# Giving every expert of a mixture-of-experts layer a slot count in plain float32: four turns of 64 slots and four of 96

### What is the reference?

```
logits = ht @ router_w + router_b            # 256 x 8
top_val, top_idx = top_k(logits, 2)
combine = sum(one_hot(top_idx) * softmax(top_val)[..., None], axis=1)
for e in range(8):                            # w_gate[e], w_up[e]: 1024 x 3584, w_down[e]: 3584 x 1024
    out = out + combine[:, e:e+1] * (silu(ht @ w_gate[e]) * (ht @ w_up[e])) @ w_down[e]
```

### Which lines change?

`KINDS` becomes

| turn | 0 | 1 | 2 | 3 | 4 | 5 | 6 | 7 |
|---|---|---|---|---|---|---|---|---|
| before | three | half | three | three | half | full | three | half |
| after | half | three | three | half | three | three | half | half |

So expert 0 (62 tokens) is worked with 64 slots in place of 96, and the largest expert (91 tokens) with 96 slots in float32 in place of 128 in float32r; the other six keep their kinds. Kind `full` is left in the extra passes only. Turn 0 is now of kind `half`, and it gets a gather of its own, written straight into the layout that `half_wide` reads, with two copies by ScalarE and no transposes; the counters of the other `half` turns shift by one. In `half_expert`, TensorE waits ahead of `turn_slots` until the first stretch's hidden values are made, and turn 0 doesn't wait for an earlier turn's additions.

```
-KINDS = ("three", "half", "three", "three", "half", "full", "three", "half")
+KINDS = ("half", "three", "three", "half", "three", "three", "half", "half")
...
-            take(places[0])
+            for h in range(2):
+                s.wait_ge(first_gathered, h + 1)
+                s.activation(xs[:, :, 64 * h:64 * h + 64], bank[(7, 3)[h]][:, 0:256].rearrange("p (j n) -> p j n", n=64),
+                             ACT.Copy).then_inc(first_x, 1)
...
-            take(places[0])
+            pe.wait_ge(disp_ready, 2)
+            for h in range(2):
+                for c in range(4):
+                    for t in range(TT):
+                        d = 4 * h + c
+                        mm = pe.matmul(bank[(7, 3)[h]][:, c * 64:c * 64 + 64], normed[:, t, d * P:(d + 1) * P],
+                                       disp[:, t, 0:64], start=(t == 0), stop=(t == TT - 1))
+                mm.then_inc(first_gathered, 1)
...
-            def half_wide(p, at, sc, b):
+            def half_wide(p, at, sc, b, first=False):
...
+                    if first and k * g % 4 == 0:
+                        pe.wait_ge(first_x, k * g // 4 + 1)
...
-                    pe.wait_ge(half_x, p.half + 1)
+                    pe.wait_ge(half_x, p.half)
                     half_wide(p, gate_at, 0, 0)
...
-            first_wide(places[0])
+            half_wide(places[0], gate_at, 0, 0, first=True)
...
                     if sc == 1:
-                        pe.wait_ge(added, p.turn * 4)
+                        pe.wait_ge(half_hid, p.step(1))
+                        if p.turn:
+                            pe.wait_ge(added, p.turn * 4)
                         turn_slots(p)
```

More of the change, by code:

```diff
@@ L434, in build_trunk @@
         half_turned = sem("half_turned")
+        first_gathered = sem("first_gathered")
+        first_x = sem("first_x")
         half_x = sem("half_x")
@@ L930, in gathered_copy @@
             def gathered_copy(p):
-                s.wait_ge(half_taken, p.half + 1)
+                s.wait_ge(half_taken, p.half)
                 s.activation(xg, bank[7][:, :], ACT.Copy).then_inc(half_copied, 1)
@@ L1367, in turn_rows @@
             def turn_rows(p):
-                pe.wait_ge(half_copied, p.half + 1)
+                pe.wait_ge(half_copied, p.half)
                 for j in range(4):
@@ L2031, in gathered_x @@
             def gathered_x(p):
-                d.wait_ge(half_turned, p.half + 1)
+                d.wait_ge(half_turned, p.half)
                 d.tensor_copy(xs.rearrange("p j n -> p (j n)"), bank[1][:, :]).then_inc(half_x, 1)
```

### What did one profiled run look like?

How to read it: one execution, slowest core, us unless ns; L and a number is a source line. 1 busy time by engine, 2 the same in 40 slices (tenths; PEclk the granted TensorE clock), 3 DMA queues, 4 the chain that set the end, 5 groups by cost and what they waited for, 6 DMA issues and landing times.

```text
span 1302.4 us, 22071 instructions
## 1 busy us (share of the span) xinstructions
PE 1278.1 (98%) x9683; PEld 799.5 (61%) x9683; DVE 434.0 (33%) x643; ACT 356.2 (27%) x540; POOL 40.3 (3%) x72
## 2 busy tenths in 40 slices
PE   8999999999999999999999999999999999999997
PEld 8879999989888544534444544453358886445333
DVE  5976544565576200010000001001049993100100
ACT  6455444446334100100000010000047882000000
POOL 6500000010000000000000000000000000000000
PEclk9999999999999999999999999999999999999999
DMA  8398556653324499999999999999999999999996
GB/s 277 126 318 279 181 192 194 188 168 130 130 98 145 173 367 391 379 413 408 410 412 408 409 411 401 374 385 412 407 411 408 407 403 409 409 369 381 412 407 258
DMA packets 139153, 418.75 MB, mean 322 GB/s; under 512 B 9201, under 2 KB 48809, under 8 KB 128297
## 3 DMA queue, kind: packets, MB, share of 16 engines
q1 hardware_dynamic: 138824, 416.72, 83.6%
q10 hardware_dynamic: 224, 0.54, 0.1%
HBM read 416.19 MB, written 1.05 MB: 320 GB/s over the span
## 4 chain that ended last, share of the span: by engine, by line
PE 85%; DMA 5%; DVE 5%; ACT 2%; SPq 2%; issue 1%; DVEq 0%; ACTq 0%
PE bank L1451 22%; PE bank L1619 11%; PE bank L1065 10%; PE bank L1066 10%; PE bank L1067 10%; PE bank L1419 10%; PE bank L1551 3%; DMA ring<-in_moe_w_gate 2%; DMA ring<-in_moe_w_up 1%; DMA ring<-in_moe_w_down 1%; DVE arena L525 1%; PE bank L1382 1%; DVE wlo L553 1%; ACT whi L547 1%; PE bank L1597 1%
## 5 line engine op out<-in xcount | busy, mean ns | idle before, releaser
L1451 PE MATMUL bank<-ring,arena 128*32 128x256 f32 (+3 forms) x3072 | 300.7, 416 | 0.9 <-DMA ring<-in_moe_w_gate 0.6
L553 DVE TENSOR_TENSOR wlo<-ring,whi 128x1024 fp32r<-128x1024 f32 x202 | 247.8, 1245 | 103.1 <-ACT whi L547 101.2
L547 ACT ACTIVATE whi<-ring 128x1024 fp32r<-128x1024 f32 x202 | 211.6, 1059 | 97.2 <-PE bank L1067 86.3
L1451 PEld LDWEIGHTS bank<-ring,arena 128*32 128x32 f32 (+1 forms) x3072 | 132.8, 119 | 157.2 <-issue 113.6
L1065 PE MATMUL bank<-xhi,whi 128*128 128x256 f32 x608 | 174.0, 286 | 4.5 <-DVE xlo L1714 2.1
L1066 PE MATMUL bank<-xlo,whi 128*128 128x256 f32 x608 | 171.9, 283 | 0.0
L1067 PE MATMUL bank<-xhi,wlo 128*128 128x256 f32 x608 | 171.9, 283 | 0.0
L1619 PE MATMUL bank<-ring,arena 128*32 128x256 f32 (+1 forms) x1344 | 149.9, 451 | 0.0
L1419 PE MATMUL bank<-ring,arena 128*64 128x512 f32 (+1 forms) x768 | 148.5, 540 | 0.0
L1065 PEld LDWEIGHTS bank<-xhi,whi 128*128 128x128 f32 x608 | 116.4, 191 | 6.5 <-DVE wlo L553 2.6
L1066 PEld LDWEIGHTS bank<-xlo,whi 128*128 128x128 f32 x608 | 116.5, 192 | 0.4
(11 more groups left out here) (282 smaller groups left out, 965.2 us busy)
## 6 DMA issues: line engine op xcount, KB each, us to landing
ring<-in_moe_w_gate SPq DMA_DIRECT2D x112, 1024.0 KB, 12.0
ring<-in_moe_w_up SPq DMA_DIRECT2D x112, 1024.0 KB, 13.7
ring<-in_moe_w_down SPq DMA_DIRECT2D x112, 1024.0 KB, 13.9
ring<-in_od_w_in SPq DMA_DIRECT2D x12, 1024.0 KB, 5.2
ring<-in_ffn_w_gate SPq DMA_DIRECT2D x11, 1024.0 KB, 7.8
ring<-in_ffn_w_up SPq DMA_DIRECT2D x11, 1024.0 KB, 6.4
ring<-in_ffn_w_down SPq DMA_DIRECT2D x11, 1024.0 KB, 5.0
ring<-in_ev_w_in SPq DMA_DIRECT2D x6, 1024.0 KB, 9.2
```

The lines of the kernel that those rows point to most:

```text
L547: eng.activation(split_half(whi, u, h), raw_half(u, h), ACT.Copy).then_inc(hi_ready, 1)
L553: eng.tensor_tensor(split_half(wlo, u, h), raw_half(u, h), split_half(whi, u, h).bitcast(F32), ALU.subtract).then_inc(lo_ready, 1)
L1451: mm = pe.matmul(bank[b + part][m * q:m * q + m, 0:c], lhs, view(MOE + u, k)[:, r, c * q:c * q + c], start=(kk == 0), stop=(kk == DT - 1))
```

### How long did it take before?

| | us |
|---|---|
| median of 3 runs | 1303.28 |
| lowest, highest | 1301.94, 1306.44 |
| the profiled execution: its own time | 1304.2 |
| the profiled execution: its span | 1302.4 |
| of that span, from the first expert matmul on | 869.8 |

### What was expected?

TensorE was taken to bound nearly every turn, the load queue close behind. Six turns end at 1087.0 us, then the queue sets a span of 1286.0, 16.4 under 1302.40; 1303.28 less 16.4 gives median 1286.9, range 1281 to 1293.

### Faster or slower?

Run time went down by 1.1%.

| | before | after |
|---|---|---|
| median | 1302.69 us (4 runs, 1301.94 to 1306.44) | 1289.51 us (4 runs, 1288.15 to 1289.99) |
| ratio | | 0.9891, 95% interval 0.9878 to 0.9904 |
| the profiled execution: its own time, its span | 1304.2, 1302.4 | 1289.76, 1287.7 |

A forecast was written before the change was run, and what follows sets the result against it.

The forecast's parts named there:

- The durations of turns copied from before: Turns 1 to 7: lengths taken from like turns of the old trace, six turns done at 1087.0 us against 1088.73 before.
- Turn 0 and its head start: Turn 0 takes 79.84 us; its loads run 3.0 us earlier, and TensorE waits 1.8 us for turn 1's fourth gate unit.
- the queue's loss in turn 0: Check on load-queue standstill: 1.8 us at the start plus 5.7 each in turns 2 and 5, 13.2 against 28.0 before.
- The gather with 64 columns: Ahead of turn 0: the gather with 64 columns for 96 gains 0 to 0.2 us, taken as nothing.
- The last two turns: Turns 6 and 7 go by the load queue: last down unit at 1274.6 us, span end at 1286.0, 16.4 less.
- From the span to the median: Whole kernel: the span's gain of 16.4 us taken off the median of 1303.28, giving 1286.9.
- The edits costed at nothing: The wait ahead of `turn_slots`, the `half` to `half` seam (0 to 1.8 us, hidden) and turn 5's splitting cost or gain nothing.
- the one on the other side: Rival: TensorE's clock falls to half in turn 7 and the kernel slows to a median near 1344 us; 5 in 100.
- the second rival: The queue's standstill only moves, to turn 5 and also turns 1 and 4: no change, 1303 us; 4 in 100.
- Never held up: Rival: the load queue never stands still in any turn, 11.4 us less, 1275.5 us; 5 in 100.
- All of TensorE's saving arrives: Rival: turn 7 doesn't wait for loads, span 1261.5 us, median 1262; 2 in 100.
- The slots sufficed: Rival that slots don't suffice: rounding overfills expert 0's 64 slots, 16 extra passes, near 3290 us; 1 in 100.

The follow-up runs named there:

- e5: The changed kernel with only a quarter (32 of 128 partitions) of each of turn 7's weight units loaded; span 1263.5 us, 1265.54 us in one execution.
- e4: The changed kernel with its turns reordered to half, three, three, half, three, half, three, half; median 1284.77 us, ratio 0.9862 to the kernel before.
- e10: The changed kernel with its turns reordered to half, three, half, three, three, half, three, half; median 1284.71 us, ratio 0.9850 to the kernel before.
- e9: The changed kernel with its turns reordered to half, three, three, half, half, three, three, half; median 1289.89 us, ratio 0.9887 to the kernel before.
- e2: The changed kernel with only expert 0 in 64 slots, the largest expert kept in 128 slots of float32r; median 1291.87 us, ratio 0.9913 to the kernel before.
- e6: The changed kernel with the largest expert back in `full` (128 slots of float32r) at turn 5; median 1291.61 us, ratio 0.9902 to the kernel before.

### Why was the prediction right, and where its sum was off?

- **The durations of turns copied from before.** Right within 1.1 us: forecast 124, 122, 84, 123, 122, 83 and 116 us for turns 1 to 7, measured 122.9, 122.0, 84.4, 122.6, 122.0, 83.5 and 116.4.
- **Turn 0 and its head start.** This is the term that was mis-sized: 3.0 us of head start for the loads, of which 1.9 came. I had the loads 3.0 us earlier relative to the turn and so no wait at the last down unit but two. The row shows the wait all the same, with two more ahead of it (0.45 and 0.54 us), and these 1.6 us are most of the 2.0 by which turn 0 (81.81 us) is longer than the 79.84 of the sum. Turn 1's fourth gate unit landed 88.2 us into turn 0 (520.30 - 432.11), not 87.1, as TensorE's timeline of the changed kernel shows:

```profile
504.65 1.94 PE L1565 MATMUL bank<-ring,arena 128*64 128x512 f32 x8 [0.57 <-DMA ring<-in_moe_w_down]
...
520.30 5.53 PE L1465 MATMUL bank<-ring,arena 128*64 128x512 f32 x72 [0.61 <-DMA ring<-in_moe_w_gate]
```

  The queue's start was counted too short as well. The first place comes free at 433.9 (432.11 + 1.8) and SyncE issues at 434.09, but the bytes come later, as SyncE's timeline and the stretches show:

```profile
434.09 2.08 SPq L627 DMA_DIRECT2D ring<-in_moe_w_up  x2
...
434.11:435.11 1.00, 1.00 (x6) 0.29 (x4) 0.00 (x0) 0.00 (x0) 0.00 (x0) 1.00 0.03 4
435.11:436.11 1.00, 1.00 (x8) 0.36 (x6) 0.00 (x0) 0.00 (x0) 0.00 (x0) 1.00 0.93 160
436.11:437.11 1.00, 1.00 (x8) 0.35 (x6) 0.00 (x0) 0.00 (x0) 0.00 (x0) 1.00 0.92 369
...
432.11:436.11 4.00, 4.00 (x21) 1.42 (x22) 1.21 (x6) 1.67 (x2) 0.00 (x0) 1.00 0.24 41
436.11:440.11 4.00, 4.00 (x22) 1.35 (x20) 0.00 (x0) 0.60 (x1) 0.00 (x0) 1.00 0.96 343
440.11:460.00 19.89, 19.89 (x98) 7.21 (x96) 1.18 (x3) 1.19 (x2) 0.00 (x0) 1.00 1.01 414
```

  So the queue's loss in turn 0 is (410-389)/410 x 81.81 = 4.2 us, not 1.8, and with 5.9 and 5.7 in turns 2 and 5 it is 15.8 us in all, not 13.2. These 2.4 us are more than the 1.1 by which the head start fell short; how the rest was made up isn't shown.

  The gather with 64 columns, counted at nothing within 0.2 us, took 3.68 us against 3.81; turn 0 began 0.5 us earlier. Its row in the timeline:

```profile
428.50 3.68 PE L1399 MATMUL bank<-arena,normed 128*128 128x64 f32 x32
```

- **The last two turns.** Forecast: the fourth gate unit of turn 7 lands 90.1 us after turn 6's start, the last down unit 97.4 later, the span ends 11.4 later. Measured: 1178.43 - 1087.82 = 90.6, 1275.80 - 1178.43 = 97.4, 1287.70 - 1275.80 = 11.9. With turn 6's start at 1087.8 in place of 1087.0 these are the 1.7 us between the forecast span of 1286.0 and 1287.7. e5 shows that it is the loads, worth 24.4 us of turn 7 where 24.5 were forecast, and that TensorE's own end was put 2.0 us early at 1261.5 (1263.5).
- **From the span to the median.** By the medians the gain is 3.2 us short of the forecast (13.2 against 16.4), and 1.7 of these are the span's. Another 0.6 is the median of before, 1302.69 with a fourth run where I started from 1303.28. The last 0.9 is that I set the new median 0.9 above the new span, as before's was above its own, and it lies 1.8 above (1289.51 against 1287.7). Neither of the last two comes from the turns or the queue.
- **The edits costed at nothing.** VectorE had the first hidden values ready at 446.86 (446.17 + 0.69) and `turn_slots` began at 452.87: 6.0 us of cover. The seam from `half` to `half` cost nothing either: turn 7's first unit, at 1171.28, has no wait ahead of it. The timeline of the changed kernel, VectorE and TensorE:

```profile
446.17 0.69 DVE L2176 TENSOR_TENSOR arena<-arena,bank 128x512 f32<-128x512 f32 x1 [12.65 <-PE bank L1433]
452.87 0.44 PE L1490 MATMUL bank<-ident,arena 128*128 128x128 f32 x2
```

- **The rivals.** The clock stayed at 1.00 through 68 us in which TensorE paused after each unit, so the one on the other side didn't come, and the swing between two levels of which the Trainium skill speaks ("TensorE: Matmul & The Clock Gate", "A second HAM failure mode: psum-queue depth-cycling") doesn't appear in these 68 us. The queue did stand still in turn 5, as feared by the second rival, but not in turns 1 and 4. "Never held up" falls by the 390 and 391 GB/s of turns 2 and 5. "All of TensorE's saving arrives" falls with e5. The slots sufficed.

### What carries over to other kernels?

When two resources are nearly even, add up each one's standstills in place of busy shares: here the span went with how long the load queue had no free place. It was 28.0 us before and 15.8 after, 12.2 less, with 14.7 off the span (0.5 of which is turn 0's earlier start; the other 2.0 aren't assigned); one standstill of 5.7 less in e4 and e10 gave another 4.7 to 5.0 by the medians. 25 us of waits on TensorE could be moved from the end to the middle of the program at no cost (e9, 0.4 us between the medians). To shorten the work of the engine that fills most of the profile pays at the place where it holds the other one up: some 37 us off turn 0 gave 11.5 (e2), and the largest expert's cheaper form gave 0.8. Read an effect of a few us from the medians too: single profiled executions of like kernels lay up to 1.8 us apart already at turn 4 (e6). With slow and fast consumers of one buffer, set them alternately, so that as few as can be begin with the buffer full behind another slow one (e4 and e10, 5 us for a change of order alone).

### What did the runs show of the hardware?

- From idle, about 1 us passed between SyncE's issue at 434.09 and bytes in number: 4 GB/s from 434.11 to 435.11, then 160 and 369 in the next two us. From 436.11 to 440.11 the queue moved 343 GB/s and from 440.11 to 460.00 414.
- A change between matmuls with 64 and with 32 stationary columns cost 0.15 us.
- TensorE's granted clock stayed at 1.00 while it was busy 54.07 of 68.00 us with a pause of about 0.6 us behind nearly each unit.
